# Two residuals computed by halves of the tokens, behind the last two output units, in a two-layer hybrid encoder

## The diff under test

Ahead of both FFNs `residual` is replaced by a "tail" that takes in units 6 and 7 of the output projection and the native pair.

- `tail_pe`: units 6 and 7 run as four half units over 512 tokens: 6 first half, 7 first half, 6 second half, 7 second half, into the two tiles of `pG`. The sums of the first half's squares come behind step 5 of the third, the first half's four row transposes behind step 0 of the fourth.
- `tail_first_pe`: the native pair, first half of the tokens for both units and all 8 tiles, then the second half. Between its steps stand the second half's sums and rows, the two shift products, and the sums of x's squares. There are no products by `keep_clock_pe` here any more; two products with the pair's weights stand ahead of the second norm's rows.
- `x_sums_pe`: TensorE sums the squares of tiles 4 to 7 of x directly, for each half 16 one-column products, and 4 more for the sum of tiles 0 to 3, which VectorE adds as before.
- `tail_dve`, `tail_act`: evacuation, squares, square adds, residual steps, `Hf` and squares of x in operations of 512 tokens, in the order written below, with the splits of the next units among them.
- `load_first` waits for less: for two evacuated tiles ahead of the first FFN, for unit 1 of the projection ahead of the second. The save of x waits for the last half step.
- The shift's products go to another part of PSUM (`shift_ps`), and waits count from new lists, since halves add more steps.

The residual between the first FFN and the attention (e = 4) keeps its form.

```diff
+        def half_cols(h):
+            return range(4 * h, 4 * h + 4)
...
             if e == 2:
-                sp.wait_ge(s_eva, 8)
+                sp.wait_ge(s_eva, 2)
+            else:
+                sp.wait_ge(s_used, u - (6 if e == 6 else 0))
...
+        def tail_pe(pe, e, u, ps):
+            def half(x, n, hook=None):
+                s, c = (u + x) % 2, (LO_H, HI_H)[n]
+                pe.wait_ge(s_lo, u + x + 1)
+                for k in range(KT):
+                    wh, wl = w_hi[:, s, k * P:(k + 1) * P], w_lo[:, s, k * P:(k + 1) * P]
+                    o = ps[x][:, c]
+                    pe.matmul(o, wh, Hh[:, k, c], start=(k == 0), stop=False)
+                    pe.matmul(o, wh, Hl[:, k, c], start=False, stop=False)
+                    mm = pe.matmul(o, wl, Hh[:, k, c], start=False, stop=(k == KT - 1))
...
+            def sums(k):
+                if k == 5:
+                    pe.wait_ge(s_addV, add_v[e] + 7)
+                    sums_pe(pe, sq_sum, cs=half_cols(0))
+            def factors(k):
+                if k == 0:
+                    rows_pe(pe, e, 0)
+            half(0, 0)
+            half(1, 0)
+            half(0, 1, sums)
+            half(1, 1, factors)
+        def tail_first_pe(pe, e, u, dst):
+            n = e // 2 - 1
+            pe.wait_ge(s_wf, 32 * (n + 1))
+            for h in range(2):
+                c = (LO_H, HI_H)[h]
+                pe.wait_ge(s_eva, EVA[e] + TAIL + 2 + 2 * h)
+                for k in range(KT):
+                    pe.wait_ge(s_hf, RES[e] + KT * h + k + 1)
+                    for x in range(2):
+                        mm = pe.matmul(dst(x)[:, c], w_f[:, x, k * P:(k + 1) * P], Hf[:, k, c], start=(k == 0),
+                                       stop=(k == KT - 1))
...
+                    if (h, k) == (0, 2):
+                        pe.wait_ge(s_addV, add_v[e + 1])
+                        pe.wait_ge(s_std, one_b[e] + 1)
+                        sums_pe(pe, sq_sum, cs=half_cols(1))
+                    if (h, k) == (0, 4):
+                        rows_pe(pe, e, 1)
+                    if (h, k) == (0, 6):
+                        shift_pe(pe, e, u, 0)
+                    if (h, k) == (1, 1):
+                        shift_pe(pe, e, u, 1)
+                    if (h, k) == (1, 4):
+                        x_sums_pe(pe, e + 1, 0)
+            x_sums_pe(pe, e + 1, 1)
+            pe.wait_ge(s_cv, e // 2)
+            for _ in range(2):
+                pe.matmul(pM[:, 1, HALF:], w_f[:, 0, 0:P], w_f[:, 0, 0:HALF], start=True, stop=True)
+            rows_pe(pe, e + 1)
+        def x_sums_pe(pe, e, h):
+            pe.wait_ge(s_std, one_b[e])
+            pe.wait_ge(s_sq, sq_b[e] + KT * (h + 1))
+            for k in range(4, KT):
+                for c in half_cols(h):
+                    pe.matmul(pM[:, 1, c:c + 1], O[:, k, c * P:(c + 1) * P], ones[:, 0:1], start=(k == 4 and c == 4 * h),
+                              stop=False, skip_group_check=True)
+            pe.wait_ge(s_addV, add_v[e] + 3 * (h + 1))
+            for c in half_cols(h):
+                mm = pe.matmul(pM[:, 1, c:c + 1], O[:, 0, c * P:(c + 1) * P], ones[:, 0:1], start=False, stop=True,
+                               skip_group_check=True)
...
+        def tail_act(act, e, u, a):
...
+            o_square(6, 0)
+            o_square(7, 0)
+            std_act(act, e, 0)
+            split_hi(act, u)
+            unnormed(0, 0)
+            o_square(6, 1)
+            unnormed(1, 0)
+            split_hi(act, u + 1)
+            unnormed(2, 0)
+            o_square(7, 1)
+            unnormed(3, 0)
+            std_act(act, e, 1)
+            for k in range(4, KT):
+                unnormed(k, 0)
+            for k in range(KT):
+                unnormed(k, 1)
+                if k == 3:
+                    shift_act(act, e, u)
+        def tail_dve(dve, e, u, g, evacuate, ready):
...
+            evacuate(6, 0)
+            o_square_dve(dve, e, 5)
+            evacuate(7, 0)
+            square(0)
+            square(1)
+            rstd_dve(dve, e, 0)
+            ready(dve)
+            step(0, 0)
+            evacuate(6, 1)
+            step(1, 0)
+            square(2)
+            step(2, 0)
+            evacuate(7, 1)
+            step(3, 0)
+            square(3)
+            ffn_pads_dve(dve, e // 6)
+            split_lo(dve, u)
+            step(4, 0)
+            rstd_dve(dve, e, 1)
+            for k in range(5, KT):
+                step(k, 0)
+            split_lo(dve, u + 1)
+            for k in range(KT):
+                step(k, 1)
+                if 1 <= k <= 3:
+                    x_square(k, 0)
+                if k == 4:
+                    shift_dve(dve, e)
+                if k >= 5:
+                    x_square(k - 4, 1)
...
         def ffn_first_pe(pe, L, u0):
-            unnormed_pe(pe, 2 + 4 * L, lambda x: pG[:, x])
+            tail_first_pe(pe, 2 + 4 * L, u0, lambda x: pG[:, x])
...
-            residual(who, e, 2, lambda k: coef[:, 1, k:k + 1], a_of(2), U_FFN0)
...
-            residual(who, e, 6, lambda k: coef[:, 5, k:k + 1], a_of(6), U_FFN1)
```

More of the change, by code:

```diff
@@ L226, in build @@
         add_p = [sum({"x": 0, "O": 0, "X": 0}[c] for c in KIND[:e]) for e in range(10)]
-        add_v = [sum({"x": KT - 1, "O": KT - 1, "X": KT - 1}[c] for c in KIND[:e]) for e in range(10)]
+        SQ_N, ADD_N = (8, 8, 6, 16, 8, 8, 6, 16), (7, 7, 9, 6, 7, 7, 9, 6)
+        T1_N, ONE_N = (8, 6, 16, 8, 8, 8, 16, 8), (1, 1, 2, 1, 1, 1, 2, 1)
+        sq_b, add_v, t1_b, one_b = ([sum(n[:e]) for e in range(9)] for n in (SQ_N, ADD_N, T1_N, ONE_N))
+        HALVES = (2, 6)
+        RES = {2: 0, 4: 16, 6: 24}
+        EVA = {2: 0, 6: 10}
+        LO_H, HI_H = slice(0, HALF), slice(HALF, SEQ)
+        TAIL = KT - 2
         splits = [sum(KIND[f] in "xX" or f == 1 for f in range(e)) for e in range(10)]
@@ L231, in o_squares_act @@
         def o_squares_act(act, e, ready):
-            for k in range(KT):
+            for k in range(TAIL):
                 ready(k)
@@ L252, in add_squares, with sums_pe @@
         def add_squares(eng, e, dst, src, added):
-            eng.wait_ge(s_sq, KT * e + max(dst, src) + 1)
+            eng.wait_ge(s_sq, sq_b[e] + max(dst, src) + 1)
             eng.tensor_tensor(O[:, dst], O[:, dst], O[:, src], ALU.add).then_inc(added, 1)
-        def sums_pe(pe, tile, first=True, last=True):
-            for c in range(CH):
+        def sums_pe(pe, tile, first=True, last=True, cs=range(CH)):
+            for c in cs:
                 mm = pe.matmul(pM[:, 1, c:c + 1], tile[:, c * P:(c + 1) * P], ones[:, 0:1],
-                               start=(first and c == 0), stop=last, skip_group_check=True)
+                               start=(first and c == cs[0]), stop=last, skip_group_check=True)
             if last:
@@ L290, in res_v, with shift_ps @@
         def res_v(e, k):
-            return KT * (e // 2 - 1) + k + 1
+            return RES[e] + k + 1
+        def shift_ps(e):
+            return pM[:, 1, HALF:HALF + 4] if e in HALVES else pG[:, 0, 0:4]
         def shift_pe(pe, e, u, x):
@@ L1730, in outa_pe @@
             unit(2, range(3, KT))
-            for j in range(3, 8):
+            for j in range(3, TAIL):
                 pe.wait_ge(s_lo, U_OUTA + j + 1)
@@ L1734, in outa_pe @@
                 unit(j, range(KT))
+            pe.wait_ge(s_t1, KT + 5)
+            tail_pe(pe, 2, U_OUTA + TAIL, (pG[:, 0], pG[:, 1]))
         def outa_act(act):
@@ L1787, in outa_dve @@
             dve.wait_ge(s_rowc, 1)
-            for j in range(8):
+            for j in range(TAIL):
                 dve.wait_ge(s_used, U_OUTA + j + 1)
@@ L2825, in wo_pe @@
             unit(0, range(LAST, KT)).then_inc(s_used, 1)
-            for j in range(1, 8):
+            for j in range(1, TAIL):
                 unit(j, range(KT)).then_inc(s_used, 1)
+            tail_pe(pe, 6, U_WO + TAIL, (pG[:, 0], pG[:, 1]))
         def wo_act(act):
```

143 lines of the change are left out of this document (95 added, 48 removed).

## The program it belongs to

```
hm = rmsnorm(x, g0) * (1 + scale1) + shift1
out = even_mixer(hm) or odd_mixer(hm)          # SSD + pooling; differential attention
x  = x + gate1 * rmsnorm(out, g1)              # the residual ahead of the FFN
hf = rmsnorm(x, g2) * (1 + scale2) + shift2
gate, val = split(hf @ w_up)
x  = x + gate2 * rmsnorm((silu(dwconv(gate)) * val) @ w_down, g3)
```

## The kernel as it stood

| | us |
|---|---|
| three timed runs, median (lowest to highest) | 2934.73 (2931.54 to 2935.47) |
| the profiled execution | 2925.35 |
| its span in the trace | 2923.3 |
| TensorE busy in the span | 2832.4 (97%) |
| VectorE busy | 1915.0 (66%) |
| ScalarE busy | 1166.2 (40%) |
| GpSimd busy | 442.1 (15%) |

### Profiler output for the unedited kernel

How to read it: one execution, slowest core, us unless ns; L and a number is a source line. 1 busy time by engine, 2 the same in 40 slices (tenths; PEclk the granted TensorE clock), 3 DMA queues, 4 the chain that set the end, 5 groups by cost and what they waited for, 6 DMA issues and landing times.

```text
span 2923.3 us, 34364 instructions
## 1 busy us (share of the span) xinstructions
PE 2832.4 (97%) x13457; PEld 2244.2 (77%) x13457; DVE 1915.0 (66%) x2480; ACT 1166.2 (40%) x1718; POOL 442.1 (15%) x323
## 2 busy tenths in 40 slices
PE   8999999999999999999999999999799999999999
PEld 4767778767678888877757888888676888887887
DVE  6448776646687666755577767766727866666254
ACT  3223325214343333424245555556614433334342
POOL 0410011460003323202000000000000232222020
PEclk9999999999999999999999999999899999999999
DMA  6434565025232222476540111111133222226453
GB/s 217 124 130 144 162 212 190 29 103 185 85 96 86 81 86 74 143 235 200 171 142 22 43 43 43 43 43 44 65 101 101 87 87 87 80 72 206 132 159 115
DMA packets 361685, 326.60 MB, mean 112 GB/s; under 512 B 11501, under 2 KB 319182, under 8 KB 361486
## 3 DMA queue, kind: packets, MB, share of 16 engines
q1 hardware_dynamic: 346406, 267.42, 29.4%
q0 software_dynamic: 12000, 48.61, 4.5%
q10 hardware_dynamic: 3120, 8.39, 0.8%
HBM read 263.88 MB, written 68.35 MB: 114 GB/s over the span
## 4 chain that ended last, share of the span: by engine, by line
PE 90%; DVE 5%; DMA 2%; ACT 2%; issue 1%; POOL 0%; SPq 0%; ACTq 0%; DVEq 0%; POOLq 0%
PE psum_gemm L1986 20%; PE psum_misc L1986 18%; PE psum_gemm L2432 8%; PE psum_gemm L218 6%; PE psum_gemm L219 6%; PE psum_gemm L222 6%; PE psum_misc L2496 3%; PE psum_gemm L2517 3%; PE psum_gemm L2505 2%; PE psum_gemm L320 2%; PE psum_misc L218 2%; PE psum_misc L219 2%; PE psum_misc L222 2%; PE psum_misc L921 1%; PE psum_misc L1469 1%
## 5 line engine op out<-in xcount | busy, mean ns | idle before, releaser
L218 PE MATMUL psum_gemm<-h_hi,w_hi 128*128 128x512 f32 x816 | 328.8, 403 | 13.6 <-DVE h_lo L403 9.7
L219 PE MATMUL psum_gemm<-h_lo,w_hi 128*128 128x512 f32 x816 | 318.2, 390 | 0.0
L200 ACT ACTIVATE w_hi<-w_raw 128x1024 fp32r<-128x1024 f32 x93 | 97.7, 1055 | 455.4 <-PE psum_gemm L222 321.7
L1911 DVE TENSOR_TENSOR ring_lo<-piece_raw,ring_hi 128x512 fp32r<-128x512 f32 x192 | 135.9, 716 | 204.0 <-ACT ring_hi L1905 203.5
L222 PE MATMUL psum_gemm<-h_hi,w_lo 128*128 128x512 f32 x816 | 251.5, 389 | 0.0
L205 DVE TENSOR_TENSOR w_lo<-w_raw,w_hi 128x1024 fp32r<-128x1024 f32 x93 | 119.1, 1284 | 162.3 <-ACT w_hi L200 162.3
L1905 ACT ACTIVATE ring_hi<-piece_raw 128x512 fp32r<-128x512 f32 x192 | 112.6, 592 | 244.7 <-PE psum_misc L1986 206.2
L218 PEld LDWEIGHTS psum_gemm<-h_hi,w_hi 128*128 128x128 f32 x816 | 153.2, 188 | 63.9 <-issue 21.4
L1986 PE MATMUL psum_misc<-h_hi,ring_hi 128*128 128x512 f32 x512 | 200.7, 392 | 0.2 <-DVE ring_lo L1911 0.2
L1986 PE MATMUL psum_misc<-h_hi,ring_lo 128*128 128x512 f32 x512 | 199.4, 389 | 0.0
L1986 PE MATMUL psum_misc<-h_lo,ring_hi 128*128 128x512 f32 x512 | 199.2, 389 | 0.0
(11 more groups left out here) (429 smaller groups left out, 6759.1 us busy)
## 6 DMA issues: line engine op xcount, KB each, us to landing
ada_w<-in_w_ada SPq DMA_DIRECT2D x28, 1024.0 KB, 5.3
w_raw<-in_f_w_up SPq DMA_DIRECT2D x52, 512.0 KB, 4.6
ffn_act_scratch<-gate_act SPq DMA_DIRECT2D x42, 512.0 KB, 2.6
piece_raw<-in_f_w_down SPq DMA_DIRECT2D x80, 256.0 KB, 3.3
piece_raw<-ffn_act_scratch SPq DMA_DIRECT2D x80, 256.0 KB, 2.9
pair_raw<-in_f_w_up SPq DMA_DIRECT2D x36, 512.0 KB, 5.0
w_raw<-in_e_w_in SPq DMA_DIRECT2D x29, 512.0 KB, 4.5
x_scratch<-x_res SPq DMA_DIRECT2D x3, 4096.0 KB, 12.6
```

Source lines behind the costliest of these rows:

```text
L200: act.activation(w_hi[:, s], w_raw[:, s], ACT.Copy).then_inc(s_hi, 1)
L218: pe.matmul(o, wh, rh[:, k, c], start=(k == 0), stop=False)
L219: pe.matmul(o, wh, rl[:, k, c], start=False, stop=False)
L1911: dve.tensor_tensor(Al[:, idx % 7, 0:n], src, Ah[:, idx % 7, 0:n].bitcast(F32), ALU.subtract).then_inc(s_wl, 1)
```

## Timing with the edit

About level: a run takes 0.42% more time than it did.

The changed kernel is slower: 2944.64 us, median of 7 runs (2939.28 to 2948.13), against 2933.22 for the kernel before (7 runs, 2931.09 to 2935.47). The ratio is 1.0042 with a 95% interval of 1.0031 to 1.0054, that is +12.3 us (+9.1 to +15.8). The forecast was 2944.4. It added +9.7 us to the time before, as +2.9 of TensorE work and +6.8 of clock; the experiments give larger sizes to both.

What follows compares the result with a forecast made beforehand. TensorE, busy for 97% of the span, was taken as the bound. Work of +2.9 and clock of +6.8 gave +9.7 us on 2925.35, so 2935.1; with 9.38 from profiled execution to median, 2944.4, range 2929 to 2952.

Steps and rivals of the forecast that it cites:

- The pair follows on unit 7 without a halt: Behind the output projection, both FFNs: first-half norm and residual finish during second-half units, so the pair follows at once.
- the fifth tile: In the pair: TensorE wants this tile at 30.8, VectorE's work ends later; 0.8 us wait at first place, none at second.
- TensorE's work at the high clock: Unit 6 to second row factors: 2.6 us later at the first place, 0.3 at the second, together +2.9 us.
- The falls: Each of four runs of 20 one-column products brings the clock down once, 3.4 us at half speed: +6.8 us together.
- The upper bound: Behind the runs ahead of the row factors: clock down a second such time, 1.7 at four points, 6.8 us more.
- the fall at 2209.6: Second place, kernel before: clock fell with TensorE busy throughout, cited against reading the no-idle-gaps rule as keeping full clock.
- The clock holds: Rival for the runs of 20: no falls, only +2.9 us, 2937.6; chance 0.24, counting at most two falls.
- Cheaper one-column products: Rival: weight loads hide, so the 80 products cost under 0.21 each; 2920.8 to 2929.2 us; 0.15, with any unseen saving.
- VectorE becomes the bound: Rival: half steps cost 1.7 us rather than 1.4, the pair waits +2.4 at each place, 2949.2 us; chance 0.06.
- It does not do what it says: Rival: the pair waits for the first half although units run ahead; no own size, counted under the third case.
- the second place has the same chain as the first: Stage between unit 7 and the pair, kernel before: second FFN's chain like the first's, with a granted clock of 0.71.
- the sharing buys nothing back: Squares of x: VectorE's seven adds ended at 804.39, TensorE came to the sums only at 805.60, so nothing gained.

Runs made afterwards that it cites:

- e2: Changed kernel with the same 40 one-column products a place, in runs of 4 or 8 between the pair's second-half steps: 2934.76 us, 1.0014 against the kernel before.
- e4: Changed kernel without its two filler products ahead of the second norm's row factors: 2938.4 us, 1.0025 against the kernel before.
- e3: Kernel before with only the sharing (TensorE sums x's squares of tiles 4 to 7), no halves: 2957.51 us, 1.0084 against the kernel before.
- e1: Changed kernel with halves kept and sharing undone, VectorE adding the squares of all eight tiles of x: 2919.79 us, 0.9961 against the kernel before.
- e5: e1 with ScalarE's two copies of the pair's result put ahead of the second norm's first h tile: 2920.6 us in its one run.
- e6: e5 without the two filler products, and one of VectorE's two early splits moved behind the reciprocal: 2914.4 us, 0.9950 against the kernel before.
- e7: e6 with four repeated products of the pair's weights behind the second row factors: 2915.83 us, 0.9950 against the kernel before.

## Afterwards

### Why the prediction was right, step by step

**The pair follows on unit 7 without a halt: right.** TensorE is busy for 23.07 of 23.07 us through units 6 and 7, and the pair's first product is at 773.69. At the fifth tile 0.8 us of wait were forecast; there are 0.37 at the first place:

```profile
773.69 5.31 PE L440 MATMUL psum_gemm<-h_unnormed,w_first 128*128 128x512 f32 x12
781.99 1.98 PE L440 MATMUL psum_gemm<-h_unnormed,w_first 128*128 128x512 f32 x4 [0.37 <-ACT h_unnormed L488]
```

None is at the second place, as forecast.

**TensorE's work at the high clock: right to 1 us a place.** The forecast was 67.25 and 66.45 us to the factors; e2, which has these instructions with the clock at 1.00, shows 67.9 and 67.3. Against before that is +4.5 rather than +2.9. The 40 one-column products are not what is missing: in e2 they take 8.35 us at the first place, as forecast (8.40). The rest is spread: four records of the pair between two short runs, for example, take 1.80 us from start to start (803.56 to 805.36), and 1.73 were forecast.

**The falls: where they are, right; the size is the term that was off.** One behind each run of 20, four in all, as forecast. Each was put at 1.7 us. The first of a place costs that (3.4 us at half speed); the second lasts 6.2 and 6.7 us, over fillers and factors, and costs 3.1 and 3.3. e2 against after gives 9.7 us for all four (8.2 by the runs' ratios), where the forecast has 6.8. The upper bound had this case in it, as a clock that stays down for a second such time. The size could have been doubted from the rows at hand: the fall at 2209.6 that the prediction itself cites went on to 2219.9 (0.53 in 2218 to 2220), over 10 us, and 0.71 over the 15.01 us of that stage is half speed for 8.7 of them. The 3.4 us came from the shortest cases, and e4 shows that one and the same fall can last twice as long. The third fall of a place, in the halt behind the factors, costs little: from the factors to the subtraction it is 30.8 us in before at both places, 30.8 and 31.3 in after.

So the two terms measure 4.5 + 9.7 = 14.2 us where 2.9 + 6.8 = 9.7 were forecast, and the stretch to the factors is 72.6 and 72.3 us where some 70 were. The runs' +12.3 (+9.1 to +15.8) holds both sums. That the predicted time lies 0.2 us from the median is partly luck: the forecast started from a median of 2934.73, and that of the runs made with the result is 2933.22; both terms were forecast too small.

**The rivals.** *The clock holds* fell with the rows at 806 to 810. *Cheaper one-column products* fell in e3: up to the fall, 816.00, the run of 80 records still goes at 20 records in 2.00 us, 0.10 each, with no load hidden. *VectorE becomes the bound* fell in e1, which gives VectorE eight adds a place more than after and is 11.4 us faster than before. *It does not do what it says* fell with the pair's start.

**What the prediction argued too weakly.** It said that the second place has the same chain as the first; the chain of before there is TensorE's alone, with repeated products and a clock at half, so what the halving took away there (6.0 us in e1, 3.7 at the first place) was not idle time. It also said that the sharing buys nothing back, and gave the seven adds that ended before TensorE wanted them. It did not carry this on to the halving alone: its own terms, 67.25 and 66.45 less 6.72 of products, give 60.5 and 59.7, which e1 shows within half a microsecond (60.9 and 60.1).

### What to carry to other kernels

A diff can hold a gain and a larger loss: price each part by itself before the sum. Halving the residual took waits and repeated products behind unit 7 off the path and was worth 11.4 us; handing VectorE's adds to the engine that is the bound added 13.4 us of products (64 at 0.21; 15.5 by the runs of e1 and e2) and 8 to 10 us of clock, and took away nothing that TensorE waited for. Where TensorE must run many one-column products, put them in short runs between wide ones, and look at the granted clock behind every run.

### What the runs showed of the hardware that was not expected

The granted clock falls with no idle time ahead of it. In after it fell to 0.50 behind 4.4 us of one-column products with TensorE busy throughout. In e3 it stayed there for 13.5 us, with the run going on through the first 7.8 of them. In e2 the same number of products in runs of up to 1.84 us, with 1.96 us of 512-column products between them, left it at 1.00. A fall has no fixed length: those behind one-column products lasted from 3.4 us (after) to 13.5 (e3), and the same one 3.4 in after and 6.8 in e4. What the chip counts in these runs was not measured.

A halt of 3.9 us behind the factors brought the clock down in after, e1, e2, e5 and e6, and not in e7 with products in it, nor in before. In e4 the clock was at half already as that halt began, and stayed there through it.
